# Eight gate units of a hybrid decoder trunk, from the state-space scan to the Strassen projection

## The diff under test

Four sets named `gates` go into the projection's second half, and make its first 8 gate units for those 1024 tokens. The scan makes the other 16, one a chunk, in four half items: `gates(0)` and `gates(1)` keep their places, those between groups 1 and 2 and behind group 3 are taken out, and the two behind the update stay. ScalarE takes an item out behind the fourth decay, not behind the second, and GpSimd splits one unit of weights in each chunk.

```diff
-SECOND_HALF = (("z", 4), ("q", 6), ("xbc", 8), ("sc", 8), ("g", 2), ("kv", 4))
+SECOND_HALF = (("z", 4), ("q", 6), ("xbc", 8), ("sc", 8), ("gates", 4), ("g", 2), ("kv", 4))
+GATES_AHEAD = 2 * dict(SECOND_HALF)["gates"]
...
-    PAIRS, UNITS, ITEMS = TILES // 2, 3 * DM // P, 6
+    PAIRS, UNITS, ITEMS = TILES // 2, 3 * DM // P - GATES_AHEAD, 4
...
             @block.sync
-                            load_unit(3 * i + 2 + k)
-                        store_item(i, 3 * k)
-                        store_item(i, 3 * k + 1)
-                        if k and not last:
-                            load_unit(3 * i + 4)
+                        if not last:
+                            load_unit(c + 2)
+                        store_item(items, c, 2 * k)
...
-                        store_item(i, 3 * k + 2)
+                        store_item(items, c, 2 * k + 1)
...
             @block.gpsimd
-                        if k == 0:
-                            split(3 * i + 2, 1)
-                        elif not last:
-                            split(3 * i + 3, 2)
-                            split(3 * i + 4, 0)
+                        if not (last and k):
+                            split(c + 1, 2 * k)
...
             @block.tensor
                         group(0)
                         gates(1)
                         group(1)
-                        gates(2)
                         group(2)
                         group(3)
-                        gates(3)
                         pe.wait_ge(b_tok_ready, c + 1)
...
                         last.then_inc(update_made, 1)
-                        gates(4)
-                        gates(5)
+                        gates(2)
+                        gates(3)
                         pe.wait_ge(yn_made, c + 1)
...
             @block.scalar
                         decays(c, k, i, 1)
-                        take_item(3 * k)
                         decays(c, k, i, 2)
                         decays(c, k, i, 3)
-                        take_item(3 * k + 1)
+                        take_item(2 * k)
...
-                        take_item(3 * k + 2)
+                        take_item(2 * k + 1)
```

More of the change, by code:

```diff
@@ L394, in _ @@
                 for slot in range(2):
-                    col = C_MERGE + (1 - slot) * P
+                    col = C_MERGE + (GATES_AHEAD + 1 - slot) * P
                     sp.dma_start(raw[slot], w["w_in"][0, :, col:col + P].rearrange("(c p) n -> p c n", p=P)
@@ L1041, in load_unit, with store_item @@
                     sp.wait_ge(w_made, u)
-                    sp.dma_start(raw[:, 0], w["w_in"][0, :, bass.ds(C_MERGE + P * u, P)].rearrange(
+                    sp.dma_start(raw[:, 0], w["w_in"][0, :, bass.ds(C_MERGE + P * GATES_AHEAD + 2 * (HDIM * u), P)].rearrange(
                         "(c p) n -> p c n", p=P)).then_inc(raw_loaded, 16)
-                def store_item(i, j):
-                    sp.wait_ge(item_taken, ITEMS * i + j + 2)
-                    sp.dma_start(d["gates"][bass.ds(3 * i + j // 2, 1), :, HALF + j % 2 * BANK:HALF + (j % 2 + 1) * BANK
+                def store_item(items, c, j):
+                    sp.wait_ge(item_taken, items + j + 2)
+                    sp.dma_start(d["gates"][bass.ds(GATES_AHEAD + c, 1), :, HALF + j % 2 * BANK:HALF + (j % 2 + 1) * BANK
                                             ].rearrange("o p t -> p (o t)"), g_out[:, j % 2]
@@ L1051, in chunks @@
                 def chunks(i, last):
+                    items = ITEMS * i
                     for k in range(2):
@@ L1077, in chunks @@
                                      ).then_inc(stored, 16)
+                sp.sem_inc(raw_loaded, 16)
                 load_sums(0, 0)
@@ L1091, in split @@
                 def split(u, slot):
-                    pool.wait_ge(raw_loaded, 16 * u - 16)
-                    wait_alone(pool, item_made, 2 * u, carried)
+                    pool.wait_ge(raw_loaded, 16 * u)
+                    wait_alone(pool, item_made, 2 * u + 2, carried)
                     pool.tensor_copy(w_hi[:, slot], raw[:, 0]).then_inc(w_hi_made, 1)
@@ L1113, in chunks @@
                                            ).then_inc(xd_made, 1)
-                        if k == 0:
-                            split(3 * i + 2, 1)
-                        elif not last:
-                            split(3 * i + 3, 2)
-                            split(3 * i + 4, 0)
+                        if not (last and k):
+                            split(c + 1, 2 * k)
                 pool.sem_inc(xd_made, 1)
+                pool.sem_inc(w_made, 1)
                 pool.memset(xdt[:, SSM:], 0.0)
@@ L1138, in gates @@
                         def gates(half):
-                            j, part = 3 * k + half // 2, half % 2
-                            slot = (j // 2 + 2) % 3
+                            j, part = 2 * k + half // 2, half % 2
+                            slot = 2 - 2 * k
                             if part == 0:
                                 if j % 2 == 0:
-                                    pe.wait_ge(w_made, 3 * i + j // 2 + 1)
+                                    pe.wait_ge(w_made, c + 1)
                                 pe.wait_ge(item_taken, ITEMS * i + j + 1)
@@ L1214, in _ @@
                 act.sem_inc(loaded[0], 16)
-                act.activation(w_hi[:, 0], raw[:, 0], ACT.Copy).then_inc(w_hi_made, 1)
                 for j in range(2):
@@ L1242, in take_item @@
                             act.wait_ge(item_made, ITEMS * i + j + 5)
-                            act.wait_ge(g_stored[j % 2], 48 * i + 16 * (j // 2) + 16)
+                            act.wait_ge(g_stored[j % 2], 32 * i + 16 * (j // 2) + 16)
                             act.activation(g_out[:, j % 2], acc[:], ACT.Copy).then_inc(item_taken, 1)
@@ L1282, in _ @@
                 dve.sem_inc(gated, 1)
-                dve.sem_inc(w_made, 1)
-                dve.wait_ge(w_hi_made, 1)
-                dve.tensor_tensor(w_lo[:, 0], raw[:, 0], w_hi[:, 0].bitcast(F32), ALU.subtract).then_inc(w_made, 1)
                 dve.wait_ge(norm_loaded, 16)
```

## The program it belongs to

```python
# x (1, 2048, 1024) f32
h = rms_norm(x, norm_pre)
(z, xbc, dt_raw, q, k, v, g_attn, u, b_sc, c_sc, g_sc, merge) = split(h @ w_in)
y_ssm  = ssd_branch(z, xbc, dt_raw, ...)      # Mamba-2 scan, chunks of 128 tokens
y_attn = attention_branch(q, k, v) * silu(g_attn)
y_sc   = b_sc * conv(c_sc * u) * silu(g_sc)
gates  = sigmoid(merge)                       # 3 x 1024 channels: 24 units of 128 columns of w_in
merged = gates[0]*(y_ssm @ p_ssm) + gates[1]*(y_attn @ p_attn) + gates[2]*(y_sc @ p_sc)
return x + rms_norm(merged @ w_out, norm_post)
```

## Baseline

| | |
|---|---|
| median of 3 runs | 2938.43 us (2933.14 to 2949.33) |
| profiled execution, its own time | 2936.59 us |
| its span | 2935.0 us |
| mean granted TensorE clock | 0.985 |
| busy: TensorE / VectorE / ScalarE / GpSimd | 2812.6 / 1592.8 / 1238.8 / 1587.0 us |
| gate matmuls of the scan (three lines) | 1152, from 1540 to 2004 us |

### Profiler output for the unedited kernel

One profiled execution on the slowest core, in us unless ns is written; L12 is line 12 of the kernel. 1 busy time (PEld: TensorE's weight loads), 2 busy tenths in 40 slices (PEclk: granted clock), 3 DMA queues, 4 the chain that ended last, 5 costly groups with the idle time before them and its releaser, 6 DMA issues. The chain is left out here.

```text
span 2935.0 us, 40526 instructions
## 1 busy us (share of the span) xinstructions
PE 2812.6 (96%) x14222; PEld 2374.6 (81%) x14222; DVE 1592.8 (54%) x2525; ACT 1238.8 (42%) x2242; POOL 1587.0 (54%) x1078
## 2 busy tenths in 40 slices
PE   6999999999999999999999999998999988899898
PEld 5788888888877888888877888887999966688787
DVE  6335235896534447865335555555667685653433
ACT  5232234333234443332325555555666653432332
POOL 7678778777767788777754454543111253332000
PEclk8999999999999999999999999999999999999999
DMA  4657336432235455322346464646555377855443
GB/s 122 152 152 240 114 115 170 126 112 87 72 94 172 131 155 133 106 89 72 94 136 181 135 186 143 182 144 214 160 164 156 119 240 234 276 182 172 157 150 107
DMA packets 462803, 436.06 MB, mean 149 GB/s; under 512 B 60737, under 2 KB 403009, under 8 KB 454977
## 3 DMA queue, kind: packets, MB, share of 16 engines
q1 hardware_dynamic: 457904, 416.87, 47.9%
q10 hardware_dynamic: 2448, 8.91, 0.8%
q0 software_dynamic: 2304, 8.39, 0.7%
HBM read 290.99 MB, written 143.13 MB: 148 GB/s over the span
## 5 line engine op out<-in xcount | busy, mean ns | idle before, releaser
L531 PE MATMUL p_acc<-h_kept,w_hi 128*128 128x512 f32 x1216 | 477.4, 393 | 4.8 <-DVE p_stage L737 3.1
L533 PE MATMUL p_acc<-h_kept,w_lo 128*128 128x512 f32 x1216 | 475.5, 391 | 0.0
L532 PE MATMUL p_acc<-h_kept,w_hi 128*128 128x512 f32 x1216 | 474.2, 390 | 0.0
L417 POOL TENSOR_TENSOR w_lo<-p_sums,w_hi 128x512 fp32r<-128x512 f32 x300 | 391.5, 1321 | 134.8 <-ACT w_hi L618 134.8
L618 ACT ACTIVATE w_hi<-p_sums 128x512 fp32r<-128x512 f32 x300 | 189.2, 632 | 477.0 <-PE p_acc L533 451.2
L531 PEld LDWEIGHTS p_acc<-h_kept,w_hi 128*128 128x128 f32 x1216 | 228.8, 188 | 54.3 <-ACT work L577 3.3
L533 PEld LDWEIGHTS p_acc<-h_kept,w_lo 128*128 128x128 f32 x1216 | 228.8, 188 | 49.8
L532 PEld LDWEIGHTS p_acc<-h_kept,w_hi 128*128 128x128 f32 x1216 | 228.9, 188 | 48.7
L531 PE MATMUL p_acc<-p_ops,w_hi 128*128 128x512 f32 x608 | 241.2, 397 | 7.1 <-DVE p_ops L719 7.1
L533 PE MATMUL p_acc<-p_ops,w_lo 128*128 128x512 f32 x608 | 239.0, 393 | 0.0
L532 PE MATMUL p_acc<-p_ops,w_hi 128*128 128x512 f32 x608 | 237.3, 390 | 0.0
(11 more groups left out here) (337 smaller groups left out, 6793.1 us busy)
## 6 DMA issues: line engine op xcount, KB each, us to landing
raw<-w_in SPq DMA_DIRECT2D x100, 512.0 KB, 5.2
p_rawb<-w_in SPq DMA_DIRECT2D x76, 512.0 KB, 5.2
s_qs<-p_stage SPq DMA_DIRECT2D x96, 256.0 KB, 4.0
work<-s_gates SPq DMA_DIRECT2D x48, 512.0 KB, 7.7
s_xbc<-p_stage SPq DMA_DIRECT2D x32, 512.0 KB, 2.6
work<-s_xbc SPq DMA_DIRECT2D x16, 1024.0 KB, 7.0
spare<-s_qs SPq DMA_DIRECT2D x16, 1024.0 KB, 5.4
att_all<-s_att SPq DMA_DIRECT2D x24, 528.0 KB, 5.2
```

Source lines behind the costliest of these rows:

```text
L417: tt(w_lo[:, k], weight(u, k), w_hi[:, k], ALU.subtract).then_inc(w_made, 1)
L531: pe.matmul(bank, hi, ops[k][:, 0, c], start=c == 0, stop=False)
L532: pe.matmul(bank, hi, ops[k][:, 1, c], start=False, stop=False)
L533: last = pe.matmul(bank, lo, ops[k][:, 0, c], start=False, stop=c == 3)
```

## Forecast, written ahead of the run

TensorE was taken to set the pace where the change acts. The sets add 76 us and the scan gives back 38, so +38 us, 2976 us; possibly earlier mixes made it 2972 us, range 2953 to 2989.

## Timing with the edit

Slower: a run takes 1.0% more time than it did.

| | before | after |
|---|---|---|
| median | 2938.44 us (2933.14 to 2949.33, 4 runs) | 2969.88 us (2968.23 to 2971.91, 4 runs) |
| profiled execution, its own time | 2936.59 us | 2968.37 us |
| its span | 2935.0 us | 2966.8 us |
| mean granted TensorE clock | 0.985 | 0.983 |
| busy: TensorE / VectorE / ScalarE / GpSimd | 2812.6 / 1592.8 / 1238.8 / 1587.0 us | 2810.7 / 1619.3 / 1249.7 / 1625.3 us |

The ratio is 1.0104, with a 95% interval of 1.0078 to 1.0129: slower by 1%. TensorE is busy for nearly the same time in both. What was added is time in which it waits.

What follows compares the result with a forecast made beforehand.

Steps and rivals of the forecast that it cites:

- The sets cost 76 us: In the projection, where TensorE is always busy: four more sets of 84 matmuls, 19.1 us each, add 76 us in full.
- The half taken out behind group 3 uncovers the chain to the norm: Scan, between group 3 and the transposes: 7.3 us of work left against a 9.4 us chain; TensorE idles 2.1 to 2.7 us more.
- The half between groups 1 and 2 uncovers the last mix: Scan, before group 3: without the half that hid group 1's take and the last mix, group 3 waits some 0.7 us.
- ScalarE's earlier decays: Scan: ScalarE no longer waits for the item between decays 1 and 2, perhaps bringing mixes earlier; 2972 us taken, not 2976.
- A chunk gets 2.4 us shorter, the scan 38 us: Scan: each chunk loses 5.45 us of matmuls but waits 2.4 and 0.7 us more, so 2.4 us shorter, scan 38 us.
- The other side: Scan: the chain contracts, TensorE stays nearly full, the whole 87 us comes back, 2928 us; faster was given 0.04.

## Afterwards

### Why the prediction was right, and where its sizes were off

**The cause.** The kernel is 31 us slower (2938.44 to 2969.88 us) because a unit made in the projection costs TensorE its full time, while a unit taken out of the scan gives back only half of its own. The four sets are 336 matmuls at 0.227 us, 76 us. The scan lost 384 matmuls, 87 us, but became only 45.2 us shorter, since TensorE now waits 28.0 us more for the norm of each chunk's output and 12.5 us more for the mixes of the decays. (A chunk is one of the scan's 16 steps; a half is 12 gate matmuls between two of TensorE's other tasks in it, and each chunk lost two halves. The mix is VectorE's product in front of each of the four groups of heads.)

**The sets cost 76 us.** It held. With the sets alone put in, the scan began 75.5 us later. In the profiled execution of the kernel after it began 79.4 us later. The 4 us between lie where the projection's two halves change: TensorE waits there 4.3 us for VectorE and not 1.6, and then makes eight matmuls at the lower clock level, 0.43 us each. A kernel with the same projection and another order in the scan waited 1.6 us there, so the sets are not the reason. What the reason is stays open.

**The half taken out behind group 3 uncovers the chain to the norm.** The mechanism held, the size was too large: 2.1 to 2.7 us a chunk were forecast, and the wait grew from 1.4 to 29.4 us, 1.75 us a chunk. The chain had been taken at 9.4 us, part of it from a chunk in which the sum with the skip took 1.58 us because GpSimd was splitting weights. It takes 1.23 us in the kernel after, where GpSimd has by then finished, and the chain is 8.9 us in a chunk of it (1820.65 to 1829.55). Two changes show the cause. 12 matmuls more a chunk in front of the wait, worth 2.73 us, lengthened the chunk by 0.69 us, and the wait was gone. And with the norm's scale taken out, so that squares, table load, root and reciprocal were no longer waited for, a chunk became 1.70 us shorter with unchanged matmuls.

**The half between groups 1 and 2 uncovers the last mix.** 0.7 us a chunk were forecast, all of it as missing cover for the take of group 1 and a mix of 0.69 us, and 12.5 us over 16 chunks, 0.78 us, came. That the two agree is luck. With GpSimd's splitting of the next weights left out, the kernel took 2958.61 us, the mix took 0.68 us, and group 3 waited 0.36 us a chunk, 5.8 us in all: this is the missing cover, half of what was forecast. The rest is GpSimd. In the kernel before, GpSimd often waited for the load of the weights (114.9 us over the scan), and its splitting ran into the last mix in 8 of 16 chunks; group 3 waited 5.1 us in these and not at all in the others. In the kernel after the weights are there in time, the splitting runs into the last mix in 15 of 16 chunks, the mix then takes 1.13 to 1.77 us, and group 3 waits 17.6 us. So of the 12.5 us by which its waits grew, about 6 are missing cover and about 7 are the two engines in each other's way. The forecast missed this second part. The small gain that it named, ScalarE's earlier decays, shows in the traces: VectorE waited 19.3 us for them in front of the mixes, and 87.0 before. What that is worth in time was not tried.

**A chunk gets 2.4 us shorter, the scan 38 us.** Measured 2.58 us (29.03 to 26.45) and 45.2 us from first to last gate matmul; what was forecast is 7 us short, in the direction of the smaller wait for the norm. The sum was +38 us, and 2972 us with a guess of 4 us for the decays; it came out at +31.4 us and 2969.88 us. That the time is met within 3 us is in part luck: the scan gave back 7 us more than forecast, and the turn between the halves, which nobody had forecast, took 4 of them in the profiled execution.

**The other side**, that the chain contracts as the waits in front of it go and 87 us come back, did not happen. VectorE's and ScalarE's steps behind group 3 depend on one another. With the splitting out of their way they got only a few tenths of a us shorter: on average the sum with the skip fell from 1.50 to 1.23 us.

**Order counts as much as amount.** With the remaining half between groups 0 and 1 moved behind group 3, the same matmuls took 2951.53 us in one execution: the wait for the norm went from 29.4 us to none, and those for the mixes rose from 22.5 to 30.5 us. Some 4 of these 18 us are the turn and not the order.

### What to carry to other kernels

An engine that is busy all the time may be busy with filler. Before work is taken from it, look at what stands behind each piece: add up the steps of the other engines that lead to the next wait, and what is left in front of that wait. Work is worth its full time only where nothing waits behind it; here a matmul saved in the scan was worth half of one added in the projection, and a leaner algorithm (84 matmuls instead of 96) could not make that up. If filler must go, take it from in front of the shortest chain. And an engine whose work starts earlier, because its input is there sooner, can run into another's step.

### What the runs showed of the hardware

The last mix of a chunk, VectorE's product of two tensors in SBUF (128x512), takes 0.69 us alone, and 1.13 to 1.77 us in the chunks of the kernel after in which GpSimd's splitting of SBUF tensors ran into it. In the chunk shown at 1817.24 it runs with GpSimd's subtraction from 1816.11 to 1818.46, and ends at 1819.00, 0.54 us after the subtraction. In the one at 1685.40 it ends at 1686.54, 0.54 us after GpSimd's copy. In one chunk of the kernel before it takes 2.85 us, from 1555.52 to 1558.37, 0.55 us after a subtraction that ran from 1555.48 to 1557.82. The two steps of VectorE with one operand in PSUM, at 1816.44 and 1816.90, start under the same subtraction and take their usual 0.42 us. With the splitting left out the product took 0.68 us. By the Trainium skill, "SBUF — State Buffer", section "Who interferes with whom", a VectorE instruction with two SBUF inputs contends with a GpSimd instruction that reads SBUF, and one with at most one such input does not, outside the 2-port modes; these rows agree with both.

TensorE's clock fell behind one wait. Where the projection's halves change, a wait of 4.29 us was followed by eight 128x512 matmuls 0.43 us apart, the level of 1.2 GHz, before the pace was 0.23 us again; a wait of 1.60 us at the same place, in another kernel with the same projection, was followed by matmuls 0.23 us apart throughout.
